# Moving three weight slabs, the residual rows and the norm rows in the load order of a hybrid decoder layer

## The chip, the cores and the metric

The kernel runs on the 8 cores of one Trainium2 chip, the same program on each, with no traffic between cores. The metric is the device time of the slowest core in microseconds (us). Three runs of the kernel before gave 398.72, 399.81 and 404.15 us; the median is 399.81.

## The reference

One decoder layer for a prompt of 512 tokens and for 8 single-token samples, all in float32, `D_MODEL` 1024:

```python
proj = x_ext @ w_in                       # q, k, v | r, k, v, low-rank parts
att  = dilated_window_attention(q, k_all, v_all, prefix)      # 8 heads
y_rw, wkv_T = rwkv7_time_mix(rw, wkv0, ...)                   # 8 heads, matrix state
h  = concat(att, y_rw) @ w_out
x1 = layer_norm(ALPHA * x + h, ln1_g, ln1_b)
hu = x1 @ w_ffn_in                        # gate 2816 | up 2816
c  = causal conv of width 3 over the gate half, with conv_prev in front
f  = (silu(c) * up) @ w_ffn_out
y  = layer_norm(ALPHA * x1 + f, ln2_g, ln2_b)
```

The time mixing is a linear recurrence over the tokens. The kernel computes it in blocks of 128 tokens by inverting, in each block and head, a triangular matrix.

## The kernel before

**Tiling and stages.** Each core owns 64 prompt tokens and one sample, but computes the projections of all the keys and values that its tokens need (512 tokens). In stage one, up to about 170 us, `w_in` streams through a ring of tiles. In stage two the inverse is built: the four token blocks go in two waves (`w` = 0, 1) of two, each with six levels of "halving" and "doubling" (`NLEV` 7, so twelve steps, `i` = 0 to 11); the dilated attention of the 8 heads, the sample's attention and state, the recurrence's chain and the products with the core's own tokens (`own_scores`, at `i` 9 and 10) are laid beside these levels. Stage three takes the late weights: 19 slabs of 128 rows by 4096 floats (2 MB each, the last 1 MB). Slabs 0 and 1 are `w_out`, 2 to 12 `w_ffn_in`, 13 to 18 `w_ffn_out`.

**Precision.** Nearly every product is done three times in a reduced float32 form: ScalarE writes a slab's high half (`slab_high`, line 1068, by the statement at line 1073; slab 0 in quarters at line 1046), VectorE subtracts it from the raw slab to get the low half (`slab_low`, line 1588), and TensorE multiplies high by high, high by low and low by high. All these products stand in the profile under the helper's line 1705.

**The load queue.** All data DMAs are issued by SyncE (SP), in one program order, each with its own waits (lines 600 to 702). The function `slab(l)` (line 665) issues one slab into a ring of five places, `raw` (three places), `raw_late` and `raw_last`; slab 0 has a place of its own. From slab 5 on a slab waits for the use of the slab five before it (`slab_used`). Slabs 0 to 3 are issued when the attention's last head has been multiplied (`a_pv`, line 661), slab 4 when the second wave's last doubling is done (`xt_ready`, line 678), because its place holds matrices of the inverse until then. After `state_ready` and `y_ready` (lines 681, 682) come the residual rows `xo`, the first norm's rows `lnp` (two broadcasts of 80 rows), the convolution state `cstate`, two stores of the recurrent state, and slab 5.

**Semaphores around the change.** `x_ready` counts ScalarE's copies of the inverse's levels: `x_copy` (line 987) adds one, `diagonal` (line 996, its last step, copies into `xf`) adds one, 14 in a wave. `sc_ps` counts TensorE's two groups `own_scores` (line 2127); the first reads `kx`, the second `bx`. `xo_landed` is raised by 16 by `xo` and by 16 by `cstate`.

**Stage three's order on the engines.** ScalarE converts slab 1 (line 1077), then squares and roots for the group norm (lines 1080, 1083), then converts slabs 2 and 3, then does the first layer norm's square and root. VectorE finishes the recurrent output, does the group norm and the mix, the low half of slab 1 (line 1603), then waits for `xo_landed` 32 (line 1631) and does the first norm, whose first operation writes `z` (line 1614). POOL waits for `xo_landed` 32 as well, to lay `cstate` beside the gate rows (line 741). TensorE multiplies slabs 0 and 1, then eight products that only keep it busy (`keep_clock(WARM_LN, ...)`, line 2285; four calls that the profile counts as eight), then waits for `ln_done` (line 2287) to transpose `x1`, and goes through the slabs of the FFN one by one.

Of the kernel before, what the change touches and what calls it, by code (L numbers as in the profile page):

```python
# [16 lines left out]
D = 1024  # L17
# [15 lines left out]
NR = 80  # L33
# [6 lines left out]
NB = T // P  # L40
# [51 lines left out]
RAW = 3  # L92
# [51 lines left out]
def layer(nc, a):  # L144
    perm = ExitStack()

    def sem(name):
        return perm.enter_context(nc.semaphore(name))

    def sb(stack, name, shape, dt=F32):  # L150
        return stack.enter_context(nc.sbuf_tensor(name, shape, dt))
# [126 lines left out]
            first_low = first_slab  # L278
    r2c = ExitStack()
    xo = sb(r2c, "xo", [NR, D])  # L280
    z = sb(r2c, "z", [NC, D])
    x1 = sb(r2c, "x1", [NC, D])
    lnp = sb(r2c, "lnp", [NR, 2, D])
    x1_hi = sb(r2c, "x1_hi", [P, KT, NC], F32R)
    x1_lo = sb(r2c, "x1_lo", [P, KT, NC], F32R)
    cstate = sb(r2c, "cstate", [P, FT, 2])
# [54 lines left out]
    def slab_raw(l):  # L341

        return slab_place(l, first_slab, raw, raw_late, raw_last)
# [16 lines left out]
    def slab_size(l):  # L360
        return SLAB if l < N_LATE - 1 else SLAB * (FT - DOWN_K * (N_DOWN - 1)) // DOWN_K
# [87 lines left out]
    xo_landed = sem("xo_landed")  # L449
    ln1_landed = sem("ln1_landed")  # L450
# [62 lines left out]
    x_ready = sem("x_ready")  # L513
# [47 lines left out]
    sc_ps = sem("sc_ps")  # L561
# [39 lines left out]
    def _(sp):  # L601
# [63 lines left out]
        def slab(l):  # L665
            n = slab_size(l)
            if l == RING:

                sp.wait_ge(slab_used, 1)
            if l > RING:  # L670

                sp.wait_ge(slab_used, l - RING + 1)
            sp.dma_start(slab_raw(l)[:, 0:n], a["late"][l, :, 0:n]).then_inc(slab_landed[(l - 1) % RING if l else RING], 16)

        for l in range(RAW + 1):
            slab(l)

        sp.wait_ge(xt_ready, 2 * STEPS)
# [1 line left out]

        sp.wait_ge(state_ready, NB)
        sp.wait_ge(y_ready, 1)
        sp.dma_start(xo[:, :], a["xo"]).then_inc(xo_landed, 16)
        for k, n in enumerate(("ln1_g", "ln1_b")):
            sp.dma_start(lnp[:, k, :], a[n].broadcast_to([NR, D])).then_inc(ln1_landed, 16)
        sp.dma_start(cstate[:, :, :], a["cstate"]).then_inc(xo_landed, 16)
        for p in range(2):
            sp.dma_start(a["wkv_out"][rows(p)], s0[rows(p), :, rows(p)]).then_inc(outs, 16)
# [1774 lines left out]
```

## Time and profile before

| | before |
|---|---|
| time, median of three runs | 399.81 us |
| time of the profiled execution | 400.63 us |
| its span, slowest core (core 1) | 397.9 us |
| spans of all cores | 393.0 to 397.9 us |
| TensorE busy | 377.5 us, 95% |
| VectorE busy | 281.6 us, 71% |
| ScalarE busy | 196.5 us, 49% |
| HBM read | 60.37 MB |

The profiled execution's time is the span of its slowest core and 2.7 us around it. A span is counted from a core's first instruction. In the profile PE is TensorE, PEld its weight loads, DVE VectorE, ACT ScalarE, POOL GpSimd, SP SyncE; a name with q behind it is that engine's instruction queue. Rows without another remark are of core 1, the slowest.

### The profile page before, as it was taken

To read this page: it belongs to the slowest core of one execution; us is meant where nothing else is said; L and a number is where in the kernel's file an instruction comes from. 1 tells how busy PE (TensorE), PEld (TensorE's weight loads), DVE (VectorE), ACT (ScalarE), POOL (GpSimd) and SP (SyncE) were. 2 spreads that over 40 slices of the span, in tenths; PEclk is the share of its full clock that TensorE was granted. 3 is DMA by queue.
4 is the path that set the end of the run, shared out by engine and by line. 5 is a ranking of instruction groups with operands and counts; after the bars stand their busy time and mean duration, and the time that the engine had idled before them with its cause. 6 is when DMAs were issued, how large, how long until landed. Compare 5 with 4: busy or idle time off the path is not lost.

```text
span 397.9 us, 9124 instructions; the slowest of 8 cores (393.0 to 397.9 us)
## 1 busy us (share of the span) xinstructions
PE 377.5 (95%) x3906; PEld 296.0 (74%) x3906; DVE 281.6 (71%) x480; ACT 196.5 (49%) x261; POOL 19.2 (5%) x23
## 2 busy tenths in 40 slices
PE   7899999999999998899999999799999999999992
PEld 3899999999999987677689788698545555556550
DVE  1677963798976272587556566487889998989934
ACT  3586554356345246333534321277457657677701
POOL 0000000000000303010000000000100000000400
PEclk9999999999999999999999999899999999999999
DMA  7962253362130051010000006997968999999400
GB/s 229 302 253 80 83 158 100 120 201 72 53 105 4 28 152 29 17 30 17 15 16 2 15 6 198 329 336 218 294 225 259 354 343 336 344 339 348 177 0 27
DMA packets 11140, 61.80 MB, mean 155 GB/s; under 512 B 2774, under 2 KB 3186, under 8 KB 8156
## 3 DMA queue, kind: packets, MB, share of 16 engines
q1 hardware_dynamic: 11100, 61.23, 47.7%
q8 instruction: 30, 0.49, 0.5%
q14 instruction: 10, 0.08, 0.1%
HBM read 60.37 MB, written 0.85 MB: 154 GB/s over the span
## 4 chain that ended last, share of the span: by engine, by line
PE 71%; DVE 12%; ACT 8%; DMA 4%; issue 2%; SPq 1%; DVEq 0%; ACTq 0%
PE banks L1705 67%; DMA low_up<-in_low_up 3%; DVE slab_lows L1159 2%; ACT s_hi L1073 2%; PE banks L1957 1%; DMA w_raw<-in_w 1%; DVE late_low L1159 1%; DVE last_low L1159 1%; ACT xx L993 1%; PE banks L2027 1%; PE banks L1918 1%; ACT hu L1090 1%; DVE w_lo L1159 1%; DVE conv L1162 1%; DVE own_lo L1159 1%
## 5 line engine op out<-in xcount | busy, mean ns | idle before, releaser
L1705 PE MATMUL banks<-x_hi,w_hi 128*128 128x258 f32 x272 | 76.4, 288 | 1.5 <-DVE w_lo L1159 0.9
L1705 PE MATMUL banks<-x_lo,w_hi 128*128 128x258 f32 x272 | 76.7, 284 | 0.7 <-DVE x_lo L1159 0.7
L1705 PE MATMUL banks<-x_hi,w_lo 128*128 128x258 f32 x272 | 76.7, 284 | 0.0
L1705 PEld LDWEIGHTS banks<-x_hi,w_hi 128*128 128x128 f32 x272 | 50.6, 189 | 4.3 <-issue 3.0
L1705 PEld LDWEIGHTS banks<-x_lo,w_hi 128*128 128x128 f32 x272 | 51.4, 189 | 1.3 <-issue 0.7
L1705 PEld LDWEIGHTS banks<-x_hi,w_lo 128*128 128x128 f32 x272 | 51.3, 189 | 0.0
L1159 DVE TENSOR_TENSOR slab_lows<-raw,s_hi 128x3072 fp32r<-128x3072 f32 (+1 forms) x11 | 41.1, 3742 | 1.8 <-ACT s_hi L1073 1.7
L1073 ACT ACTIVATE s_hi<-raw 128x3072 fp32r<-128x3072 f32 (+1 forms) x11 | 33.8, 3083 | 0.8 <-DMA raw<-in_late 0.6
L755 ACT ACTIVATE w_hi<-w_raw 128x1024 fp32r<-128x1024 f32 x17 | 18.1, 1062 | 32.2 <-DMA w_raw<-in_w 32.1
L1705 PE MATMUL banks<-s_hi,x_hi 128*67 128x512 f32 x66 | 28.8, 449 | 0.0
L1159 DVE TENSOR_TENSOR w_lo<-w_raw,w_hi 128x1024 fp32r<-128x1024 f32 x17 | 20.7, 1225 | 9.0 <-ACT w_hi L755 8.6
L1705 PE MATMUL banks<-s_hi,x_lo 128*67 128x512 f32 x66 | 25.3, 396 | 0.0
L993 ACT ACTIVATE xx<-banks 128x256 f32<-128x256 f32 (+1 forms) x24 | 9.7, 405 | 20.7 <-PE banks L1957 20.0
L1705 PE MATMUL banks<-xx,at 64*64 64x64 f32 x640 | 12.1, 221 | 5.9 <-issue 2.8
L1117 ACT ACTIVATE hu<-banks,par 67x512 f32<-67x512 f32 x11 | 7.5, 685 | 19.1 <-PE banks L1705 18.0
L1705 PEld LDWEIGHTS banks<-xx,at 64*64 64x64 f32 x640 | 10.5, 134 | 8.5 <-ACT xx L993 5.5
L1705 PE MATMUL banks<-s_hi,h_hi 128*67 128x512 f32 x40 | 15.8, 396 | 0.4 <-ACT s_hi L1073 0.4
L1705 PE MATMUL banks<-s_hi,h_lo 128*67 128x512 f32 x40 | 15.7, 393 | 0.0
L1705 PE MATMUL banks<-slab_lows,x_hi 128*67 128x512 f32 x42 | 15.7, 393 | 0.0
L775 ACT ACTIVATE pre<-banks 128x516 f32<-128x516 f32 x13 | 7.8, 604 | 15.6 <-PE banks L1705 15.5
L1705 PEld LDWEIGHTS banks<-xt,pc_even 64*64 64x64 f32 x384 | 12.8, 146 | 3.4 <-issue 2.4
L1705 PEld LDWEIGHTS banks<-s_hi,x_hi 128*67 128x67 f32 x66 | 9.0, 137 | 8.5 <-issue 1.7
(356 smaller groups left out, 791.3 us busy)
## 6 DMA issues: line engine op xcount, KB each, us to landing
raw<-in_late SPq DMA_DIRECT2D x11, 2048.0 KB, 12.8
w_raw<-in_w SPq DMA_DIRECT2D x17, 512.0 KB, 3.8
raw_late<-in_late SPq DMA_DIRECT2D x3, 2048.0 KB, 12.8
raw_last<-in_late SPq DMA_DIRECT2D x3, 2048.0 KB, 12.9
own_raw<-in_w_qr SPq DMA_DIRECT2D x3, 1024.0 KB, 6.0
first_float<-in_late SPq DMA_DIRECT2D x1, 2048.0 KB, 11.4
abias<-in_abias SPq DMA_DIRECT2D x8, 132.0 KB
x_raw<-in_x SPq DMA_DIRECT2D x2, 512.0 KB, 8.6
```

What stands on the lines that cost most here:

```text
L755: ac.activation(w_hi[:, s % W_RING, :], w_raw[:, s % W_RING, :], ACT.Copy).then_inc(w_hi_ready, 1)
L775: ac.activation(halves(out), banks[:, b:b + 2, 0:XH], ACT.Copy).then_inc(in_copied, 1)
L993: ac.activation(out, made, ACT.Copy).then_inc(x_ready, 1)
L1073: ac.activation(slab_high_half(l)[:, 0:n], slab_raw(l)[:, 0:n], ACT.Copy).then_inc(slab_hi, 1)
L1090: ac.activation(zq[:, :], z[:, :], ACT.Square, bias=lst[:, 1:2], accum_out=lst[:, 2:3]).then_inc(sqrt_done, 1)
L1117: ac.activation(hu[:, i % 2, :], banks[0:NC, i % 2, :], ACT.Copy, scale=par[0:NC, COL["halo"]:COL["halo"] + 1])\
L1159: return ve.tensor_tensor(out, a0, a1, op)
L1162: return ve.scalar_tensor_tensor(out, a0, s, a1, op0, op1)
L1705: return pe.matmul(out, l, r, start=start, stop=stop)
L1918: ins = pe.transpose(banks[:, tok_bank(n, i), quarter(c)], x[:, c, token(n)], ident)
L1957: ins = pe.transpose(banks[:, 2 * k + i // 2, (i % 2) * P:(i % 2) * P + P], xt[:, k, quarter(i)], ident)
L2027: ins = pe.transpose(banks[:, 5, n * OT:(n + 1) * OT], probs[:, h % 2, token(n)], ident[0:OT, 0:OT])
```

## The change

Slab 0 is issued alone where slabs 0 to 3 were issued. Then SP waits for the first group of own scores (`sc_ps` 1) and issues `xo` and the first norm's rows, which came after `y_ready` before. Then it waits until the inverse's last copies are done in both waves (`x_ready` 28) and issues slabs 1 to 3. Slab 4 keeps its wait, and `cstate` and all that follows it keep their places. The tile `lnp` changes places with `z` and `x1` in SBUF, so that it lies over the keys (`kx`) and values (`vx`), which are no longer needed by then. Nothing else differs.

```diff
     xo = sb(r2c, "xo", [NR, D])
+    lnp = sb(r2c, "lnp", [NR, 2, D])
     z = sb(r2c, "z", [NC, D])
     x1 = sb(r2c, "x1", [NC, D])
-    lnp = sb(r2c, "lnp", [NR, 2, D])
...
-        for l in range(RAW + 1):
-            slab(l)
-
-        sp.wait_ge(xt_ready, 2 * STEPS)
-        slab(RAW + 1)
-
-        sp.wait_ge(state_ready, NB)
-        sp.wait_ge(y_ready, 1)
+        slab(0)
+
+        sp.wait_ge(sc_ps, 1)
         sp.dma_start(xo[:, :], a["xo"]).then_inc(xo_landed, 16)
         for k, n in enumerate(("ln1_g", "ln1_b")):
             sp.dma_start(lnp[:, k, :], a[n].broadcast_to([NR, D])).then_inc(ln1_landed, 16)
+
+        sp.wait_ge(x_ready, 14 * (NB // 2))
+        for l in range(1, RAW + 1):
+            slab(l)
+
+        sp.wait_ge(xt_ready, 2 * STEPS)
+        slab(RAW + 1)
+
+        sp.wait_ge(state_ready, NB)
+        sp.wait_ge(y_ready, 1)
         sp.dma_start(cstate[:, :, :], a["cstate"]).then_inc(xo_landed, 16)
```

## Rows read from the trace of the kernel before

**Rows 1.** The page, part 4: the chain that ended last, by line.
```profile
PE banks L1705 67%; DMA low_up<-in_low_up 3%; DVE slab_lows L1159 2%; ACT s_hi L1073 2%; PE banks L1957 1%; DMA w_raw<-in_w 1%; DVE late_low L1159 1%; DVE last_low L1159 1%; ACT xx L993 1%; PE banks L2027 1%; PE banks L1918 1%; ACT hu L1090 1%; DVE w_lo L1159 1%; DVE conv L1162 1%; DVE own_lo L1159 1%
```
**Rows 2.** Chain of waits, 246 to 292 us: start us, us, what.
```profile
249.21 2.78 issue
...
286.77 0.70 DVE z L1614 x2
```
**Rows 3.** DMA queues (packets, MB, share), first 244 to 249.3 us, then 249 to 251.
```profile
q1 hardware_dynamic: 104, 1.59, 99.3%
...
q8 instruction: 1, 0.02, 3.5%
```
**Rows 4.** Timeline of TensorE (start us, us, what): two rows of core 1, two of core 2.
```profile
246.93 1.04 PE L1957 MATMUL banks<-cst,xt 128*128 128x128 f32 x8
257.82 1.04 PE L1957 MATMUL banks<-cst,xt 128*128 128x128 f32 x8
...
245.37 1.04 PE L1957 MATMUL banks<-cst,xt 128*128 128x128 f32 x8
252.26 1.04 PE L1957 MATMUL banks<-cst,xt 128*128 128x128 f32 x8
```
**Rows 5.** Windows: engines' busy us, then granted clock, DMA share, GB/s.
```profile
252.00:258.00 6.00, 6.00 (x93) 5.74 (x93) 2.04 (x5) 2.01 (x2) 0.00 (x0) 0.72 0.98 328
254.00:256.00 2.00, 2.00 (x44) 2.00 (x42) 0.77 (x3) 0.16 (x1) 0.00 (x0) 0.50 1.04 352
```
**Rows 6.** Timeline of ScalarE.
```profile
259.37 2.58 ACT L1001 ACTIVATE xf<-xt 64x512 f32<-64x512 f32 x4
...
270.56 3.62 ACT L1073 ACTIVATE s_hi<-raw 128x4096 fp32r<-128x4096 f32 x1
274.69 0.40 ACT L1080 ACTIVATE jtmp<-banks 128x268 f32<-128x268 f32 x1 [0.51 <-PE banks L1705]
```
**Rows 7.** Line 673, 240.6 to 242.6 us: issue ns, issue times, us to landing (slabs 0 to 3).
```profile
L673 SPq DMA_DIRECT2D raw<-in_late x3: 427/429/1094, 241.1 to 242.0; - x3
L673 SPq DMA_DIRECT2D first_float<-in_late x1: 352/352/352, 240.7 to 240.7; - x1
...
DMA to landing us min/median/max: 11.4/20.4/28.7
```
**Rows 8.** Line 686, the same view: the convolution state.
```profile
L686 SPq DMA_DIRECT2D cstate<-in_cstate x1: 426/426/426, 277.1 to 277.1; - x1
...
DMA to landing us min/median/max: 6.4/6.4/6.4
```
**Rows 9.** Timeline of VectorE.
```profile
275.03 0.69 DVE L1159 TENSOR_TENSOR s<-ktv_later,dmask 128x512 f32<-128x512 f32 x1
...
285.92 0.68 DVE L1614 SCALAR_TENSOR_TENSOR z<-xo,banks 67x512 f32<-67x512 f32 x1 [1.30 <-PE banks L1705]
```
**Rows 10.** Line 673 at 297.8 us (slab 7), then line 693 (the second norm's rows).
```profile
L673 SPq DMA_DIRECT2D raw<-in_late x1: 328/328/328, 297.8 to 297.8; - x1
...
DMA to landing us min/median/max: 11.5/11.5/11.5
...
L693 SPq DMA_DIRECT2D lnp<-in_ln_g x1: 2086/2086/2086, 298.1 to 298.1; - x1
...
DMA to landing us min/median/max: 11.4/11.5/11.6
```
**Rows 11.** Line 673 on core 2, 239 to 240.8 us (slabs 0 to 3).
```profile
L673 SPq DMA_DIRECT2D raw<-in_late x3: 428/432/728, 239.5 to 240.5; - x3
L673 SPq DMA_DIRECT2D first_float<-in_late x1: 352/352/352, 239.1 to 239.1; - x1
...
DMA to landing us min/median/max: 8.5/17.7/26.0
```
**Rows 12.** Timeline of TensorE, 285 to 291 us.
```profile
286.57 3.60 PE L1705 MATMUL banks<-cst 128*128 128x512 f32 x8
```
**Rows 13.** Timeline of ScalarE, 325 to 370 us: the longest wait for a slab.
```profile
335.35 2.77 ACT L1073 ACTIVATE s_hi<-raw 128x3072 fp32r<-128x3072 f32 x1 [0.33 <-DMA raw<-in_late]
```

More of the change, by code:

```diff
@@ L673, in slab @@
             sp.dma_start(slab_raw(l)[:, 0:n], a["late"][l, :, 0:n]).then_inc(slab_landed[(l - 1) % RING if l else RING], 16)
-        for l in range(RAW + 1):
+        slab(0)
+        sp.wait_ge(sc_ps, 1)
+        sp.dma_start(xo[:, :], a["xo"]).then_inc(xo_landed, 16)
+        for k, n in enumerate(("ln1_g", "ln1_b")):
+            sp.dma_start(lnp[:, k, :], a[n].broadcast_to([NR, D])).then_inc(ln1_landed, 16)
+        sp.wait_ge(x_ready, 14 * (NB // 2))
+        for l in range(1, RAW + 1):
             slab(l)
@@ L682, in _ @@
         sp.wait_ge(y_ready, 1)
-        sp.dma_start(xo[:, :], a["xo"]).then_inc(xo_landed, 16)
-        for k, n in enumerate(("ln1_g", "ln1_b")):
-            sp.dma_start(lnp[:, k, :], a[n].broadcast_to([NR, D])).then_inc(ln1_landed, 16)
         sp.dma_start(cstate[:, :, :], a["cstate"]).then_inc(xo_landed, 16)
```

## The prediction

> **What bounds the kernel now.** The page comes first: two thirds of the chain that ended last are TensorE's products at line 1705 [rows 1]. So only a time at which TensorE stands still, or at which the chain leaves it, can be won or lost. The chain of waits around the change shows both kinds [rows 2]. At 249.21 us TensorE stands for 2.78 us with "issue": no engine and no transfer of the kernel released it. From there on the chain reaches `z` at 286.77 us, the first operation of the first norm. What follows the norm hangs on it one to one, so whatever makes `z` late makes the kernel late.
>
> The DMA view cut to two windows says what the 2.78 us are [rows 3]. Between 244 and 249.3 us only the data queue moves; between 249 and 251 there is one packet of the queue named instruction, and TensorE goes on at 251.99 us. I read this as TensorE waiting for its own code while the slabs' data go first. Core 2, the fast one, shows what the place costs without the stall: from one group of transposes to the next it takes 252.26 - 245.37 = 6.89 us, core 1 takes 257.82 - 246.93 = 10.89 us [rows 4]. The stall is worth 4.0 us on the slowest core, of which 2.78 are the standstill. The rest is mostly clock: the granted mean is 0.72 over the next 6 us, with 0.50 in the middle, which is 1.2 GHz [rows 5].
>
> **The gate.** The new code issues slabs 1 to 3 when `x_ready` reaches 28, the end of ScalarE's copies into `xf`: 259.37 + 2.58 = 261.95 us on core 1 [rows 6], against 241.1 us now [rows 7]. I call this moment the gate; it lies on the path itself, so the times below hold relative to it.
>
> **What waits behind the gate on SP.** Slabs 1 to 4 follow one another (slab 4's own wait ends a little after the gate), then come `cstate`, `wkv_out` and slab 5. The `cstate` line stays where it is, and it is the second of the two landings for which VectorE waits (`xo_landed` 32) before `z`. Before the change `cstate`, issued at 277.1, landed 6.4 us later, at 283.5 us [rows 8], 2.4 us ahead of `z` at 285.92 [rows 9]. After it, `cstate` is issued at about the same place (its wait, `state_ready`, ends at 275.03 + 0.69 = 275.7 us [rows 9]), 14 us behind the gate, with half of four slabs of 2 MB still ahead of it in the same queue.
>
> Does it have to wait for them? One group decides: the 320 KB of `ln2_g`, issued at 298.1 right behind slab 7, took 11.4 us, and slab 7, issued at 297.8, took 11.5 [rows 10]. They landed 0.2 us apart. A small transfer lands when the big one ahead of it has landed.
>
> **How long four slabs take.** On core 1 the four that are queued today go out from 240.7 us, and the last, issued at 242.0, lands 28.7 us later: 30.0 us [rows 7]. On core 2 it is 240.5 + 26.0 - 239.1 = 27.4 us [rows 11]. These are the bounds; I take 29.5, near core 1, since the slowest core sets the time, and a little under it since the cores should reach the gate closer together. The Trainium skill, "DMA: Bandwidth & Descriptors", section Bandwidth, gives about 358 GB/s to a core whose neighbour streams too. By that 8.39 MB would take an estimated 23.4 us and some first bytes, and the sum would come out some 5 us lower; the windows show 328 to 352 GB/s [rows 5], and the measured 27.4 to 30.0 us stand.
>
> **The sum on the slowest core**, against its own 400.63 us (span 397.9 and 2.7 around it):
> - `z` waits for `cstate`: gate + 29.5 + 0.2 (a small transfer's distance behind the slab) = gate + 29.7. Today it is gate + 285.92 - 261.95 = gate + 24.0. **+5.7 us**, between 27.6 - 24.0 = +3.6 and 30.2 - 24.0 = +6.2.
> - TensorE has its eight warming products, 286.57 to 290.17 [rows 12], and then waits for the norm; with `z` late it idles some 3 to 6 us. After 2.78 us of standstill it ran 6 us at 0.72 [rows 5], 1.7 us lost where products fill the time, as they do after the norm. Part of the low clock may fall into the idling: **+1.0**, between 0 and +1.7.
> - The stall at 249 us. It came while the first slab was still landing (issued 240.7, in after 11.4 us [rows 7]), and that slab stays where it is; only what queues behind it goes, and 0.96 MB of `xo` and `lnp` comes instead, from the first own scores on. The first slab may land sooner, as on core 2 (8.5 us [rows 11]). **-1.5**, between 0 and -4.0.
> - Late in the run ScalarE waits three times for a slab, 0.33 us at the longest [rows 13]. With `z` late the ring gets ahead: **-0.4**, between 0 and -0.8.
> - Slab 1's conversion on ScalarE: it starts at 270.56 today, gate + 8.6, and would start with the landing, gate + 8.5 to 11.4 [rows 7, 11]. It takes 3.62 us, and the group norm's square, at gate + 12.7, is behind it [rows 6]: 0 to 2.3 us late. This delays the same `z` and hides in the wait for `cstate`: **0**. Without that cover it costs its full size. Slabs 2 to 4 are converted after it, and `z`'s delay gives them the time.
> - **0** each: three issues on SP at some 244 us, where SP had nothing to do; the norm rows' early landing (no one waited for them); the moved place of `lnp`; POOL's copy of `cstate`, which only the first convolution needs.
>
> Sum: 400.63 + 5.7 + 1.0 - 1.5 - 0.4 = 405.4 us. The profiled run lies 0.8 over the median of 399.81, probably through a longer stall, of which the change would take a part; I take 0.4 off: **405.0 us**. With the terms' ends, not all at once, this case runs from 402 to 408.
>
> **Rivals.**
> 1. *Faster: `cstate` does not wait.* If 22 KB get past the slabs in flight, `z` keeps its place, and with only one slab in flight the code arrives in time: -4.0 for the stall, 0 to +2.3 for slab 1's late conversion, now uncovered. 400.6 - 4.0 + 1.2 = 397.8 us, between 396.6 and 398.9. It decides if `cstate` lands before gate + 24. For it: its rows are tiny, 176 bytes. The Trainium skill, same page, section Queues, rings and completion order, says that completion is not first in, first out per issuing queue where transfers use different numbers of engines. Against it: rows 10, a transfer that is small as well. Chance 0.10.
> 2. *Slower still: the burst is dense and the stall stays.* All cores send their four slabs at one moment. If that is no faster than core 1 today, the code waits as long as now and the whole 1.7 us of clock is lost: 400.6 + 6.2 + 1.7 = 408.5 us. For it: the first slab alone is still landing when TensorE stalls (240.7 + 11.4 = 252.1 against 249.2 us [rows 2, 7]). Against: core 2 did not stall with the same slab in flight [rows 4]. Chance 0.08. The skill's same section says that an engine drains a whole packet of one queue before it turns to another; by that one slab is enough to hold the code back, which would set the stall's term to 0.
> 3. *The change does not do what it says.* If ScalarE's wait for the first slab, not the slabs behind it, were what holds TensorE at 249 us, the stall would stay, and only that: 406.9 us, the sum without its third term. TensorE goes on before that slab is in (251.99 against 252.1 us), so I give it 0.02.
>
> The forecast has 0.80. The range 401 to 408 holds nearly all of it and rival 3; rival 1 and most of rival 2 lie outside. A change of 2%, 8.0 us, is about what a measurement of this kernel can tell from none: over 407.8 lie rival 2 and the forecast's edge, 0.10; under 391.8 lies no case, 0.01; between them 0.89.
>
> **What would show it.** The profile after should have `cstate` landing some 29 us behind the `xf` copies and directly behind slab 4; VectorE idle before `z`, released by that DMA; TensorE idle between the warming products and the transposes of `x1`, with a granted clock under 1 near 290 to 300 us; a shorter "issue" gap near 249 us; ScalarE's wait for slab 1 in front of the square. The prediction is wrong if `z` starts on TensorE's release, or if `cstate` lands ahead of slab 4.

## The result and the profile after

The changed kernel took 408.9 us, the median of six runs (406.07 to 409.56); the kernel before took 400.16 us beside it. The ratio is 1.019, with a 95% interval of 1.0151 to 1.0229. Timed again on another chip it was 1.019 once more (1.0162 to 1.0217). So it is slower by at least 1.5%, and whether by more than 2% stays open. The median lies 0.9 us above the range that was given (401 to 408); 1.019 times the earlier median of 399.81 is 407.4, inside it. Executions with one or two cores at a visibly lower clock are left out of all comparisons, and where a profile has such cores (experiments 4 and 10) they are not read.

The chain that ended last, by line, from the page (core 2), has a member that [rows 1] did not have, the load of the convolution state:
```profile
PE banks L1710 69%; DMA cstate<-in_cstate 4%; DMA raw<-in_late 3%; DMA x_raw<-in_x 2%; ACT s_hi L1078 2%; PE banks L1962 1%; DVE slab_lows L1164 1%; DVE last_low L1164 1%; DVE late_low L1164 1%; ACT xx L998 1%; PE banks L2032 1%; PE banks L1923 1%; ACT hu L1095 1%; DVE conv L1167 1%; DVE z L1619 0%
```
Lines stand five further down than before. All rows from here on are of core 4, the slowest of the profiled execution (406.53 us, span 404.4), unless another core is named. Its chain of waits (start us, us, what) answers to [rows 2]:
```profile
249.18 1.97 issue
...
274.89 15.94 DMA cstate<-in_cstate
290.83 0.02 issue
290.85 1.31 DVE z L1619 x4
```
The standstill near 249 us is still there, and in front of `z` the chain now leaves the engines for 15.94 us and follows one transfer of 22 KB. VectorE, in its timeline, stands for 6.41 us before `z`, released by that transfer, where [rows 9] had 1.30 us and a release by TensorE:
```profile
290.85 0.68 DVE L1619 SCALAR_TENSOR_TENSOR z<-xo,banks 67x512 f32<-67x512 f32 x1 [6.41 <-DMA cstate<-in_cstate]
```
Up to the gate, ScalarE's timeline has the copies that end it at 258.52 + 2.57 = 261.09 us [rows 6], and the DMA queues between 244 and 249.3 us [rows 3] are as full as before, with one slab, `xo` and the norm's rows in place of four slabs:
```profile
258.52 2.57 ACT L1006 ACTIVATE xf<-xt 64x512 f32<-64x512 f32 x4
...
q1 hardware_dynamic: 106, 1.57, 99.9%
```
The views of lines 673 and 691 (issue ns, issue times, then us from issue to landing) show slab 4 and `cstate`, which answers to [rows 8]:
```profile
L673 SPq DMA_DIRECT2D raw_late<-in_late x1: 428/428/428, 264.1 to 264.1; - x1
...
DMA to landing us min/median/max: 26.5/26.5/26.5
...
L691 SPq DMA_DIRECT2D cstate<-in_cstate x1: 328/328/328, 274.9 to 274.9; - x1
...
DMA to landing us min/median/max: 15.9/15.9/15.9
```
264.1 + 26.5 = 290.6 us for the slab and 274.9 + 15.9 = 290.8 us for `cstate`: the small transfer, issued 10.8 us later, landed 0.2 us behind the big one. TensorE's timeline and two windows (engines' busy us, then granted clock, DMA share, GB/s) show the price behind it:
```profile
286.38 3.60 PE L1710 MATMUL banks<-cst 128*128 128x512 f32 x8
295.10 1.37 PE L2294 MATMUL banks<-cst,x 67*128 67x67 f32 x8 [5.12 <-DVE x L1167]
296.44 2.80 PE L1710 MATMUL banks<-s_hi,x_hi 128*67 128x512 f32 x6
...
291.00:294.00 3.00, 0.00 (x0) 0.00 (x0) 2.64 (x6) 1.54 (x3) 0.20 (x1) 0.96 0.99 328
294.00:300.00 6.00, 4.90 (x16) 2.82 (x17) 4.70 (x6) 3.72 (x4) 0.00 (x0) 0.50 1.00 390
```
The eight warming products end at 289.98 us, TensorE idles for 5.12 us, and then works up to 300 us at a granted 0.50, which is 1.2 GHz.

**Where the time went.** A span can be cut at three moments of the profile: the gate (end of the copies into `xf`), `z`, and ScalarE's first copy into `hu`, from which the rest of the layer runs. Each is a start or an end in a timeline; the pieces add up to the span. "After again" is the second timing's profile, e12_after_again in the next section.

| us, slowest core | before, core 1 | after, core 4 | after again, core 0 | forecast of the change |
|---|---|---|---|---|
| up to the gate | 261.95 | 261.09 | 264.16 | -1.5 (the stall) |
| gate to `z` | 23.97 | 29.76 | 29.85 | +5.7 |
| `z` to `hu` | 11.84 | 13.66 | 13.73 | +1.0 (the clock) |
| `hu` to the end | 100.12 | 99.91 | 99.91 | -0.4 |
| span | 397.9 | 404.4 | 407.6 | +4.8 |

The spans of all cores (us, mean granted clock), after:
```profile
core 0: 398.1 us, clock 0.981
core 1: 404.3 us, clock 0.989
core 2: 403.6 us, clock 0.984
core 3: 396.9 us, clock 0.993
core 4: 404.4 us, clock 0.981
core 5: 398.9 us, clock 0.986
core 6: 398.7 us, clock 0.986
core 7: 403.3 us, clock 0.985
```
In each pair of neighbours (0 and 1, 2 and 3, 4 and 5, 6 and 7) one core is 4.6 to 6.7 us behind the other. Before, the pairs lay 2.1 to 3.3 us apart.

### The profile page after: what moved, and what is told of

The parts are those of the page before. It is cut to its first block, busy times and chain, and to the rows that moved or that the text cites. A ratio compares the mean times of both kernels' runs of the same rounds, so it can differ in the third digit from the quotient of the medians.

```text
span 403.6 us, 9124 instructions; the slowest of 8 cores (396.9 to 404.4 us)
## 1 busy us (share of the span) xinstructions
PE 377.2 (93%) x3906; PEld 296.6 (73%) x3906; DVE 281.3 (70%) x480; ACT 196.0 (49%) x261; POOL 18.3 (5%) x23
## 4 chain that ended last, share of the span: by engine, by line
PE 73%; DMA 9%; DVE 8%; ACT 7%; issue 2%; SPq 0%; ACTq 0%; DVEq 0%
PE banks L1710 69%; DMA cstate<-in_cstate 4%; DMA raw<-in_late 3%; DMA x_raw<-in_x 2%; ACT s_hi L1078 2%; PE banks L1962 1%; DVE slab_lows L1164 1%; DVE last_low L1164 1%; DVE late_low L1164 1%; ACT xx L998 1%; PE banks L2032 1%; PE banks L1923 1%; ACT hu L1095 1%; DVE conv L1167 1%; DVE z L1619 0%
## 5 line engine op out<-in xcount | busy, mean ns | idle before, releaser
L1710 PE MATMUL banks<-s_hi,x_hi 128*67 128x512 f32 x66 | 30.4, 476 | 0.0
L1710 PE MATMUL banks<-s_hi,h_hi 128*67 128x512 f32 x40 | 15.9, 397 | 1.2 <-ACT s_hi L1078 1.2
L1710 PEld LDWEIGHTS banks<-s_hi,x_lo 128*67 128x67 f32 x66 | 9.1, 138 | 8.5 <-issue 3.5
## 6 DMA issues: line engine op xcount, KB each, us to landing
first_float<-in_late SPq DMA_DIRECT2D x1, 2048.0 KB, 12.9
```

The lines of the kernel that those rows point to most:

```text
L1710: return pe.matmul(out, l, r, start=start, stop=stop)
```

## The experiments

Every kernel is compared with the kernel before on the same chip (medians 400.8 to 401.4 us). An expectation names its theories by letter where it has several; in the first ones A is the forecast's, that all follows from `cstate` landing behind the slabs.

**1. `cstate` early.** The changed kernel, with one line moved:
```diff
         sp.dma_start(xo[:, :], a["xo"]).then_inc(xo_landed, 16)
+        sp.dma_start(cstate[:, :, :], a["cstate"]).then_inc(xo_landed, 16)
...
-        sp.dma_start(cstate[:, :, :], a["cstate"]).then_inc(xo_landed, 16)
```


> The changed kernel with one line moved: cstate is issued with xo and the norm rows, ahead of the gate. Theory A (the first norm waits for cstate behind slabs 1 to 4, and TensorE then runs at half clock): z is released by TensorE again, 24.0 to 25.5 us after the gate instead of 27.0 to 30.2; no low clock after the norm; the time falls by 5 (wait) and 2.7 (clock) us to 400 to 401.5 us, level with the kernel before, since the stall near 249 us stays. Theory B (the burst of slabs 1 to 4 is late as such: slab 1's conversion on ScalarE starts up to 1.5 us late, slab 3's 3.4): z stays over 26 us behind the gate and the time over 404 us.

Measured: 403.79 us, ratio 1.007 (1.004 to 1.010). `z` (VectorE's timeline, core 4) is released by TensorE again, and no granted clock of 0.50 follows the norm:
```profile
286.02 0.68 DVE L1619 SCALAR_TENSOR_TENSOR z<-xo,banks 67x512 f32<-67x512 f32 x1 [1.31 <-PE banks L1710]
```
The ratio fell by 0.012, 4.8 us, which confirms the mechanism. But 0.007, 2.8 us, remains over the kernel before, more than was expected. ScalarE's timeline (core 4) shows what had been covered:
```profile
271.43 3.62 ACT L1078 ACTIVATE s_hi<-raw 128x4096 fp32r<-128x4096 f32 x1 [1.73 <-DMA raw<-in_late]
...
319.51 2.77 ACT L1078 ACTIVATE s_hi<-raw 128x3072 fp32r<-128x3072 f32 x1 [2.66 <-DMA raw<-in_late]
...
343.94 2.77 ACT L1078 ACTIVATE s_hi<-raw 128x3072 fp32r<-128x3072 f32 x1 [2.53 <-DMA raw<-in_late]
```
Slab 1's conversion waits 1.73 us, and `z` comes at gate + 24.91. From 311 us on nearly every slab is waited for, 13.2 us of ScalarE's time in all, and the piece from `hu` to the end takes 102.73 us where it took 100.12. In the changed kernel the late `z` had given the slabs this time.

**2. Slab 4 behind `cstate`.** The changed kernel, with slab 4's wait and issue moved behind `cstate`:
```diff
-        sp.wait_ge(xt_ready, 2 * STEPS)
-        slab(RAW + 1)
-
         sp.wait_ge(state_ready, NB)
         sp.wait_ge(y_ready, 1)
         sp.dma_start(cstate[:, :, :], a["cstate"]).then_inc(xo_landed, 16)
+        sp.wait_ge(xt_ready, 2 * STEPS)
+        slab(RAW + 1)
```


> The changed kernel with slab 4 issued behind cstate instead of ahead of it. Theory A with transfers served in the order of issue: cstate lands directly behind slab 3, 20 to 23 us after the gate, ahead of z's other operand; z 24.0 to 25.5 us after the gate, 400 to 402 us, as when cstate is issued early; slab 4 lands near 291 us, still before its conversion. Theory C (cstate is slow by itself, by its 176-byte rows under load, not by its place in the order): it still lands 13 to 16 us after its issue and the time stays over 405 us.

Measured: 405.13 us, ratio 1.0103 (1.0071 to 1.0135). The view of `cstate` on core 3, the slowest (span 401.7):
```profile
L688 SPq DMA_DIRECT2D cstate<-in_cstate x1: 328/328/328, 275.3 to 275.3; - x1
...
DMA to landing us min/median/max: 9.1/9.1/9.1
```
With one slab fewer ahead it lands after 9.1 instead of 15.9 us, directly behind slab 3, and `z` starts on TensorE's release at gate + 25.2. The transfer is not slow in itself; it is as late as what is queued ahead of it. The time stays 3 us over what was expected: on core 3 the piece from `hu` to the end takes 103.2 us, so the slabs are late here as in experiment 1.

**3. More warming, first try.** `WARM_LN` 4 to 9 in the changed kernel, so eighteen warming products instead of eight.

> The changed kernel with nine calls of warming products before the first norm instead of four, so that TensorE is busy while VectorE waits for cstate. Theory A: z stays 27 to 30.2 us after the gate; on the cores that wait longest the granted clock stays 1.0 after the norm and the first product of the feed-forward part takes 2.5 to 2.7 us less; the time falls by about as much, to 405 to 406 us. Rival: the low clock falls into the waiting and costs 1 us or less, as predicted: 407 to 408 us.

Measured: 406.71 us, ratio 1.0138 (1.0077 to 1.0199). `z` stayed at gate + 29.9 on the slower cores, and on three of them a shorter stretch of 0.50 remained behind a gap of 1.0 to 1.4 us. The interval overlaps the changed kernel's, so experiment 7 repeats it with more products.

**4. Smaller transfers.** The kernel before, with slabs 0 to 3 each in four transfers of 1024 columns, so that their packets are 4 KB instead of 16 KB.
```diff
-            sp.dma_start(slab_raw(l)[:, 0:n], a["late"][l, :, 0:n]).then_inc(...)
+            pieces = 4 if l <= 3 else 1
+            for q in range(pieces):
+                x = slice(n // pieces * q, n // pieces * (q + 1))
+                sp.dma_start(slab_raw(l)[:, x], a["late"][l, :, x]).then_inc(...)
```


> The kernel before with slabs 0 to 3 each loaded in four transfers of 1024 columns (4 KB rows). Theory D (the code packet for TensorE waits on its DMA engine for the end of one whole transfer's share, eight rows, so that slab 0 alone is enough to hold it back): with shares a quarter as long the stall near 249 us is 0 to 0.5 us on every core and the time 2 to 4 us shorter, 396 to 398 us. Rival E (the code waits for what is queued, however cut, or for memory that all cores load at once): the stall stays 1 to 3 us on the cores that load last and the time 399 to 401 us.

Measured: ratio 1.0014 (0.9981 to 1.0046). TensorE's timeline on core 1 has the standstill at the same product as before:
```profile
250.62 0.33 PE L1708 MATMUL banks<-xx,at 64*64 64x64 f32 x3 [1.30 <-issue]
```
The trace's packet records do not name the DMA engine of a packet, but they can be counted. In the kernel before, 97 to 134 packets of 16 KB had started on the data queue, from slab 0 on, when the instruction packet did; over 16 engines that is 6 to 8 on each (97 to 134 KB). Here it was 373 and 363 packets of 4 KB on cores 1 and 3, about 23 on each (93 and 91 KB). Slab 0 is 128 packets of 16 KB, or 512 of 4 KB: nearly all of it or all of it went ahead of the code before, and here some 70% of it. That is the share of nearly three transfers, eight rows each, so the code does not wait for one transfer's share, as theory D has it.

**5. The rows alone.** The changed kernel with slabs 0 to 3 back at attention's end; only `xo` and the norm's rows stay early, and `cstate` where it was:
```diff
-        slab(0)
+        for l in range(RAW + 1):
+            slab(l)
...
-        sp.wait_ge(x_ready, 14 * (NB // 2))
-        for l in range(1, RAW + 1):
-            slab(l)
```


> Changed kernel with the slabs put back: slabs 0 to 3 are all issued at the end of attention as before the change, only xo and the two ln1 rows stay early (with the first own scores), and cstate stays where it was. Theory (all of the loss comes from the slabs' later burst, the rows' early place costs nothing): z is released by TensorE at gate + 24, cstate lands well ahead of it, the low clock after the norm is gone, the tail is 100.1 us as before: 400 us, between 398.5 and 401.5. Rival (the 0.96 MB of rows, now in front of the last slabs' landing, costs by itself): 403 us or more, with a longer standstill near 249 us or a later slab 1.

Measured: 400.35 us, ratio 0.999 (0.9955 to 1.0026). `cstate` lands after 6.7 us again, and `z` is released by TensorE. The rows' move costs nothing that can be measured; the whole loss belongs to the slabs.

**6. Slab 0's conversion in one piece.** The kernel before, with slab 0 converted on ScalarE in the inverse's last step alone:
```diff
-            if i in (STEPS - 2, STEPS - 1):
+            if i == STEPS - 1:
...
-                for q in range(2):
-                    x = slice(SLAB // 4 * (2 * (i % 2) + q), SLAB // 4 * (2 * (i % 2) + q + 1))
+                for q in range(4):
+                    x = slice(SLAB // 4 * q, SLAB // 4 * (q + 1))
...
```
The expectation calls this a part of the change. It is not: the changed kernel converts slab 0 in two halves, as the kernel before does. Only experiments 9 and 10 have this edit too.

> Kernel before with one part of the change alone: ScalarE converts slab 0 in one piece in the inverse's last step instead of in two halves over the last two. Theory: the part is hidden, 399.5 to 400.5 us. Rival (the longer piece stands in front of the copies that the inverse's end needs): gate and z some 1.5 us later, 401.5 us or more.

Measured: 400.36 us, ratio 0.9998 (0.998 to 1.0016): nothing. The timelines of TensorE and ScalarE on core 2 show that the standstill stays although ScalarE no longer waits for slab 0 at that time:
```profile
249.80 0.33 PE L1706 MATMUL banks<-xx,at 64*64 64x64 f32 x3 [1.19 <-issue]
...
258.25 3.90 ACT L1046 ACTIVATE first_high<-first_float 128x1024 fp32r<-128x1024 f32 x4
```

**7. The changed kernel again, and with twenty warming products** (`WARM_LN` 10).

> The changed kernel itself once more, as the reference for the other two runs on the same chip: 406 to 409.5 us.

> Changed kernel with twenty warming products ahead of the norm instead of eight, so that they end some 0.5 us before the norm hands over on the slower core of each pair. z stays where it is (gate + 29.9). Theory (the low clock behind the norm costs 1.7 us of its own): no granted clock of 0.5 between 290 and 305 us on the slower cores, and the time 1.3 to 2 us under the changed kernel's on the same chip. Rival (the low clock costs nothing, since the products behind the norm wait for slabs anyway): the low clock is gone and the time is the changed kernel's within 0.5 us.

Measured on one chip: 408.91 us, ratio 1.019 (1.0162 to 1.0217), for the changed kernel; 406.09 us, ratio 1.0129 (1.010 to 1.0157), with twenty products. The intervals don't meet. Windows and TensorE's timeline of the latter, core 4:
```profile
291.00:294.00 3.00, 3.00 (x9) 1.33 (x8) 2.49 (x6) 0.98 (x1) 0.24 (x1) 1.00 1.00 341
294.00:297.00 3.00, 2.81 (x14) 1.36 (x13) 2.09 (x5) 1.04 (x5) 0.00 (x0) 1.00 0.96 377
297.00:303.00 6.00, 6.00 (x23) 2.94 (x22) 5.57 (x4) 3.24 (x3) 0.00 (x0) 1.00 0.68 285
...
296.79 1.58 PE L1710 MATMUL banks<-s_hi,x_hi 128*67 128x512 f32 x6
```
The granted clock stays at 1.00, which is 2.4 GHz. The six products that took 2.80 us behind the idling take 1.58 us, and `z` to `hu` falls from 13.7 to 11.61 us, below the kernel before. `z` did not move (gate + 30.2). So the low clock costs 2.1 us here (0.006, or 2.4 us, by the ratios), against the 1.0 that was forecast.

The chain of the changed kernel's second profile (core 0, span 407.6) has the same two places, larger:
```profile
249.56 3.14 issue
...
277.96 16.02 DMA cstate<-in_cstate
```

**8. `cstate` early and slabs 1 to 3 earlier.** Experiment 1, with the slabs issued at the second own scores instead of the gate:
```diff
-        sp.wait_ge(x_ready, 14 * (NB // 2))
+        sp.wait_ge(sc_ps, 2)
         for l in range(1, RAW + 1):
             slab(l)
```


> Changed kernel with cstate issued beside xo (as in the first experiment) and slabs 1 to 3 issued at the second own scores, some 12 us ahead of the gate; slab 0 stays alone at attention's end. Theory (with cstate early, what remained over the kernel before was the ring: slabs 1 to 4 starting at the gate make slab 1's conversion and slabs 7 to 16 late): slab 1 is converted in time, the tail goes back to 100.1 to 100.8 us, the standstill near 249 us stays at 1 to 2 us because slab 0 is still ahead of the code: 400 to 401.5 us. Rival (what remained was the standstill and the pair's slower core, whatever the ring): 403 to 404 us, as with the early cstate alone.

Measured: 401.28 us, ratio 0.9996 (0.9976 to 1.0016). On core 3, the slowest (span 397.8), `z` comes at gate + 24.00 and `hu` to the end takes 100.12 us. In its timelines the standstill is still there, while slab 1 is no longer waited for:
```profile
251.81 0.33 PE L1710 MATMUL banks<-xx,at 64*64 64x64 f32 x3 [2.06 <-issue]
...
270.40 3.62 ACT L1078 ACTIVATE s_hi<-raw 128x4096 fp32r<-128x4096 f32 x1
```
So the 2.8 us that experiment 1 left were the late slabs. With both costs gone the kernel is level with the one before, standstill and all.

**9. All four slabs behind the code.** Slabs 0 to 3 issued only after the first own scores, then `xo`, `cstate` and the norm's rows; and ScalarE converts slab 0 in one piece, as in experiment 6 (contrary to the expectation, the changed kernel does not):
```diff
-        slab(0)
-
         sp.wait_ge(sc_ps, 1)
+        for l in range(RAW + 1):
+            slab(l)
         sp.dma_start(xo[:, :], a["xo"]).then_inc(xo_landed, 16)
+        sp.dma_start(cstate[:, :, :], a["cstate"]).then_inc(xo_landed, 16)
...
-        sp.wait_ge(x_ready, 14 * (NB // 2))
-        for l in range(1, RAW + 1):
-            slab(l)
...
-            if i in (STEPS - 2, STEPS - 1):
+            if i == STEPS - 1:
...
```


> All four slabs are issued only after the first own scores, some 5 us later than before the change, with xo, cstate and the ln1 rows behind them; ScalarE converts slab 0 in one piece in the inverse's last step, as in the changed kernel. Theory (the standstill at 249 us is TensorE's code waiting for the slab data that is already queued when the code is asked for, near 244 us): the code is asked for before the slabs, so the turns there take 6.9 to 7.2 us on all cores, z comes at gate + 24, and the time is 397 to 398.5 us, with perhaps up to 1.5 us of standstill at the next packet of code. Rival (the code has another cause to be late, or the standstill only moves to the next packet): 399 to 401 us. Rival (slabs that start 5 us later make the ring late, as in the kernel with the early cstate): ScalarE waits for slabs over 10 us in all after 300 us, 400 us or more.

Measured: 398.25 us, ratio 0.9954 (0.9935 to 0.9973), faster than both kernels by a little. On core 3, the slowest (span 396.7), in TensorE's timeline the 64 products that used to be cut in 61 and 3 run through, and the DMA queues (packets, MB, share; 244 to 249.3 us) have the code's packet in a queue that is only half busy:
```profile
248.36 1.16 PE L1707 MATMUL banks<-xx,at 64*64 64x64 f32 x64
254.13 1.04 PE L1959 MATMUL banks<-cst,xt 128*128 128x128 f32 x8
...
q1 hardware_dynamic: 53, 0.87, 49.2%
q8 instruction: 1, 0.02, 1.5%
```
On all eight cores this packet starts before the first packet of a slab. From group to group of transposes it is 6.9 us on every core. The moved conversion alone gave nothing in experiment 6, so the gain needs the new order of the transfers. That order was not tried without the moved conversion; slab 0 lands only at 244.4 + 12.2 = 256.6 us on core 3, behind ScalarE's copies that start at 254.82 us. The late ring is there too, on cores 3 and 4 (10.6 and 8.3 us of ScalarE's waits after 300 us; core 3's last piece takes 101.95 us), so part of the gain is given back.

**10. One slab, then three, both behind scores.** As 9, moved conversion included, with slabs 1 to 3 at the second own scores.

> Slab 0, xo, cstate and the ln1 rows go out after the first own scores, slabs 1 to 3 after the second own scores; ScalarE's conversion of slab 0 as in the changed kernel. Theory (code waits for data queued ahead of it): neither place has a full queue when code is asked for, so no standstill near 249 us and little near 255, z at gate + 24: 396 to 397.5 us. Rival (late ring, as in the kernel with the early cstate): the tail grows over 101 us and ScalarE waits over 10 us in all for slabs after 300 us: 399 us or more.

Measured: 399.52 us, ratio 0.9967 (0.994 to 0.9995), not the 396 to 397.5 that was expected. The standstill near 249 us is gone on all cores, but another stands at the code's next packet, 0.5 to 1.5 us on six cores, and core 6 waits 12.0 us for slabs after 300 us. How much of the missing gain is due to which was not settled.

## Why the prediction was right or wrong

**The main term was right.** `z` waits for `cstate`, which lands directly behind slab 4: gate + 29.76 and + 29.85 on the slowest cores against a forecast 29.7, that is +5.8 and +5.9 us against +5.7. Experiments 1 and 2 show the cause by taking it away in two ways (`z` is released by TensorE again), experiment 5 by putting the slabs back. Slab 4 and `cstate` landed 0.2 us apart, so rival 1 falls. The Trainium skill's figure ("DMA: Bandwidth & Descriptors", section Bandwidth), by which four slabs would take an estimated 23.4 us, was rightly left out of the sum: on core 4 they took 290.6 - 261.1 = 29.5 us, and the measurement decides.

**The clock was too small a term.** +1.0 was taken out of 0 to 1.7; the slowest cores lost 1.8 and 1.9 us between `z` and `hu`, and experiment 7 gives 2.1 for the low clock alone. The step that failed is "part of the low clock may fall into the idling": the idling lasted until 295 us, the low clock came at 294 and covered the transposes and the first products almost whole. It was also lower than where the size was taken from: 0.50 over those 6 us, against a mean of 0.72 [rows 5], so even the upper end of 1.7 was too small.

**The stall's term was wrong.** -1.5 was taken because the first slab "may land sooner, as on core 2". It did not: with no slab behind it in the queue it took 12.3 us on the slowest core (13.3 on core 0 in the second profile) against 11.4 before [rows 7], and the standstill was 1.97 and 3.14 us against 2.78 [rows 2]. Up to the gate that gave -0.9 and +2.2 us. Core 2 had been misread. It had the same four slabs queued as core 1 [rows 7, 11]; it was the faster core of its pair, with slab 0 in 8.5 us after an issue at 239.1 us, where its neighbour, core 3, issued at 240.7 and needed 11.2 us. In the changed kernel line 673's view shows both kinds, the slower core of a pair (core 4) and the faster of another (core 3):
```profile
L673 SPq DMA_DIRECT2D first_float<-in_late x1: 352/352/352, 240.7 to 240.7; - x1
...
DMA to landing us min/median/max: 12.3/12.3/12.3
...
L673 SPq DMA_DIRECT2D first_float<-in_late x1: 351/351/351, 239.8 to 239.8; - x1
...
DMA to landing us min/median/max: 9.1/9.1/9.1
```
One slab, with the rows behind it, is enough to hold the code back on the slower core of each pair, for 1.2 to 2.0 us in the first profile. Experiment 4 tests one reading of that. The Trainium skill (same page, section Queues, rings and completion order) says that an engine drains a whole packet of one queue before it turns to another. Read as one row, or as one transfer's rows on an engine, this is not borne out: with rows of a quarter of the size the standstill stayed (1.30 us on core 1). Experiment 9 shows the cure: when the slabs are issued some 4 us later, the code goes ahead of them. No row shows when the code is asked for; that it is asked for near 244 us is inferred from this.

**The tail's term** had the right sign, 0.2 of the 0.4. Its reason, "the ring gets ahead", is not shown: ScalarE's waits for slabs after 300 us are 1.56 us on core 4 of the first profile and none on core 0 of the second, against 0.76 us before, and the piece takes 99.91 us in both. What the late `z` did is keep the ring from falling behind; experiment 1 shows the piece 2.6 us longer once `z` is not late. **Slab 1's conversion** was rightly put at nothing: `z`'s wait covered it, and uncovered it cost 0.9 us (gate + 24.9 instead of 24.0).

**The rivals.** The cause was the forecast's, but on the slowest cores two of the three things that rival 2 added came true as well: the stall still there, and the clock's whole cost. The third did not: the four slabs took 29.5 and 29.2 us (core 0 of the second profile), the forecast's figure, against the 30.0 of rival 2. Its 408.5 us are nearer to the median of 408.9 than the forecast's 405.0. It had a chance of 0.08, too little, since the evidence held against it was that same reading of core 2. Rival 3 falls with experiment 6: there ScalarE does not wait for slab 0 before 258 us, and TensorE stands near 249 us all the same.

## What to carry to other kernels

A small load that a critical operation waits for lands when the large ones ahead of it in the queue have landed: count what stands ahead of it at the moment it is issued, and issue it before them. When a wait is taken away, look for the lateness that it covered; here 2.8 us of late slabs were hidden behind a `z` that was 5.8 us late. And a core that shows a place without a stall proves nothing for the slow one until it is known what sets the two apart.

## What the runs showed of the hardware

- **Neighbouring cores share unequally.** In the profiles of both kernels, and of experiments 5, 6, 8 and 9, the core of a pair that issued its first slab earlier in its own span was the faster: 2 MB landed in 8.7 to 9.7 us there and in 11.7 to 12.9 us on its neighbour, in the changed kernel, though the issues lay only 0.3 to 1.7 us apart. Each core's times count from its own first instruction, so which of two neighbours issues first is not shown, nor is the reason for the unequal shares.
- **Code loads wait in line with data.** TensorE's code comes in packets of 16 KB. With no slab data ahead, the packet started at 244.4 us, 4.9 us before the products at which TensorE had stood (experiment 9, core 3). With 6 to 8 packets of 16 KB gone ahead of it on each DMA engine (a mean over 16), it started as late as 249.4 us and TensorE stood for 2.78 us (core 1 before). Every standstill near 249 us is at the same product. Cutting the data four times finer did not end the standstill.
- **Idling costs twice.** Five microseconds without a product were followed by a window of six at a granted 0.50, and twelve more warming products, which compute nothing that is used, gave 2.4 us back.
